# The down projection's weights are issued from GpSimd's queue instead of SyncE's

**Profile.** The page is one execution under the profiler, slowest core; times in us unless marked ns, Lnnn a source line. Parts: engine busy times, 40 slices in busy tenths (PEclk is TensorE's granted clock), DMA queues, the critical chain, the costliest instruction groups (busy, mean ns, idle before and its releaser), DMA issues.

```text
span 1456.3 us, 21194 instructions
## 1 busy us (share of the span) xinstructions
PE 1280.3 (88%) x6911; PEld 586.9 (40%) x6912; DVE 499.2 (34%) x1079; ACT 234.2 (16%) x527; POOL 41.5 (3%) x70
## 2 busy tenths in 40 slices
PE   4997999997797899678989997768979999998997
PEld 2664666664535344123333243122333444232442
DVE  2245978775415313112223132112311313111323
ACT  1122333341500011000011011000110111100101
POOL 2002000000201000000000000000000000000000
PEclk9999999998998999889999999889999999999998
DMA  9105011210264499999999999999999999999954
GB/s 297 43 15 182 26 40 32 65 33 15 88 259 184 196 369 419 417 417 417 419 418 418 417 418 418 418 419 415 418 418 419 417 416 418 419 418 417 420 224 181
DMA packets 100093, 431.82 MB, mean 297 GB/s; under 512 B 20666, under 2 KB 29173, under 8 KB 67284
## 3 DMA queue, kind: packets, MB, share of 16 engines
q1 hardware_dynamic: 98654, 429.35, 73.5%
q0 software_dynamic: 784, 1.46, 0.4%
q10 hardware_dynamic: 622, 0.59, 0.1%
HBM read 429.51 MB, written 2.23 MB: 296 GB/s over the span
## 4 chain that ended last, share of the span: by engine, by line
PE 54%; DMA 23%; SPq 12%; DVE 4%; issue 3%; ACT 2%; DVEq 2%; ACTq 1%
PE bank L524 50%; DMA arena<-in_w_gate_up_dram 22%; SPq L342 10%; PE bank L527 4%; SPq L372 2%; DVE arena L1327 1%; DMA arena<-in_w_in_dram 1%; ACT arena L1090 1%; DVEq L1607 1%; DMA arena<-in_conv_w_dram 1%; DVE arena L1330 0%; DVE m L1535 0%; DVE s L1577 0%; DVE arena L1570 0%; DVEq L1534 0%
## 5 line engine op out<-in xcount | busy, mean ns | idle before, releaser
L524 PE MATMUL bank<-arena 128*64 128x512 f32 (+9 forms) x6138 | 1187.6, 539 | 119.2 <-DMA arena<-in_w_gate_up_dram 70.9
L524 PEld LDWEIGHTS bank<-arena 128*128 128x128 f32 (+5 forms) x6138 | 505.2, 150 | 762.3 <-issue 549.2
L1330 DVE TENSOR_SCALAR arena<-bank 128x512 f32<-128x512 f32 (+3 forms) x94 | 63.0, 671 | 677.2 <-PE bank L524 667.7
L1090 ACT ACTIVATE arena<-bank 128x384 f32<-128x384 f32 (+3 forms) x246 | 114.8, 487 | 392.4 <-PE bank L524 217.2
L527 PE MATMUL bank<-cst,arena 128*128 128x128 f32 (+5 forms) x593 | 94.7, 288 | 38.1 <-DMA arena<-in_conv_w_dram 11.8
L1296 ACT ACTIVATE arena<-arena 128x512 f32<-128x512 f32 x36 | 22.7, 630 | 559.4 <-DVE arena L1330 559.4
L527 PEld LDWEIGHTS bank<-cst,arena 128*128 128x128 f32 (+5 forms) x593 | 68.4, 146 | 81.0 <-issue 50.7
L1327 DVE TENSOR_TENSOR arena<-arena,bank 128x512 f32<-128x512 f32 (+2 forms) x116 | 72.4, 677 | 22.5 <-PE bank L524 22.0
L1577 DVE TENSOR_REDUCE s<-arena 128x8 f32<-128x512 f32 x64 | 43.9, 686 | 44.5 <-ACT arena L1221 40.4
L1570 DVE SCALAR_TENSOR_TENSOR arena<-arena,cw 128x256 f32<-128x256 f32 x128 | 58.4, 496 | 1.8 <-issue 1.4
L1221 ACT ACTIVATE arena<-bank 128x512 f32<-128x512 f32 x64 | 38.3, 598 | 90.3 <-PE bank L524 89.1
(11 more groups left out here) (175 smaller groups left out, 274.8 us busy)
## 6 DMA issues: line engine op xcount, KB each, us to landing
arena<-in_w_gate_up_dram SPq DMA_DIRECT2D x96, 2048.0 KB, 21.3
arena<-in_w_down_dram SPq DMA_DIRECT2D x128, 1024.0 KB, 22.8
arena<-in_w_gate_up_dram SPq DMA_DIRECT2D x64, 1024.0 KB, 24.6
arena<-in_cache_kv_latent_dram SPq DMA_DIRECT2D x64, 128.0 KB, 2.0
arena<-in_w_in_dram SPq DMA_DIRECT2D x2, 2048.0 KB, 19.2
arena<-in_w_out_dram SPq DMA_DIRECT2D x1, 4096.0 KB, 13.3
arena<-in_w_in_dram SPq DMA_DIRECT2D x2, 1344.0 KB, 11.0
arena<-in_w_uq_dram SPq DMA_DIRECT2D x1, 1152.0 KB, 7.6
```

What stands on the lines that cost most here:

```text
L524: return pe.matmul(out, lhsT, rhs, start=a, stop=b)
L1090: return act.activation(out, in_, ACT.Copy)
L1330: return dve.tensor_scalar(out, a, s1, s2, op0, op1) if s2 is not None else dve.tensor_scalar(out, a, s1, None, op0)
```

**Starting point.**

| | before |
|---|---|
| time, median of 3 (lowest, highest) | 1459.47 us (1458.32, 1460.4) |
| profiled execution | 1458.15 us, span 1456.3 us |
| PE (TensorE matmul) busy | 1280.3 us, 88% |
| DVE, ACT, POOL busy | 34%, 16%, 3% |
| HBM read | 429.51 MB |
| queue q1 (hardware), SyncE's | 98654 packets, 429.35 MB, 73.5% of 16 engines' span |
| queue q0 (software), GpSimd's | 784 packets, 1.46 MB, 0.4% |
| down weights, 128 issues of 1024 KB | median 22.8 us from issue to landing |

**Computes.**

```python
# 32 experts, 4 per token, D_MODEL = D_EXPERT = 1024
# w_gate_up (32, 1024, 2048): 8 MB an expert; w_down (32, 1024, 1024): 4 MB an expert
logits = xt @ w_router + b_router
top_logit, top_expert = lax.top_k(logits, 4)
gates = jax.nn.softmax(top_logit, axis=-1)
...
def expert_block(args):
    xb, e = args
    gu = xb @ w_gate_up[e] + b_gate_up[e]
    gate = jnp.minimum(gu[:, :1024], 7.0)
    up = jnp.clip(gu[:, 1024:], -7.0, 7.0)
    h = (up + 1.0) * gate * jax.nn.sigmoid(1.702 * gate)
    return h @ w_down[e] + b_down[e]
```

**Modification.** GpSimd issues the four down parts of every expert on its own DMA queue, with the same waits on `dn_used`, in a loop of its own that begins once the table of items is there. Expert 0's four go out once the attention's rows are done. SyncE issues gate-up parts only and no longer waits on `dn_used`. Sizes, buffers, the arrival semaphores that TensorE waits for, and all arithmetic stay as they are.

```diff
-                elif part < 5:
+                else:
                     row = 128 * (part + 3)
                     at, arrived = R_GU + 2048 * (part + 3), f"gu_in{part}"
                     size, k, src = 2048, 1, w_gate_up[0, bass.ds(e[0], 1), row:row + 128]
-                else:
-                    u = part - 5
-                    at, arrived = R_DN + 2048 * u, f"dn_in{u}"
-                    size, k, src = 2048, 2, w_down[0, bass.ds(e[0], 1), 256 * u:256 * u + 256]
...
             sp.wait_ge(S("attn_rows"), 2)
             sp.wait_ge(S("out"), 16 * 14)
-            for part in range(9):
+            for part in range(5):
                 weights((0, 0), part)
...
-            def parts3_8(e):
+            def parts34(e):
                 begin = first_item(e[0], 1)
                 for part in (3, 4):
                     gu_free(begin, part + 3)
                     weights(e, part)
-                for u in range(4):
-                    dn_free(begin, u)
-                    weights(e, 5 + u)
...
+            def down_weights(e, u):
+                src = w_down[0, bass.ds(e, 1), 256 * u:256 * u + 256]
+                pool.dma_start(sb[:, R_DN + 2048 * u:R_DN + 2048 * u + 2048].rearrange("p (k n) -> p k n", k=2),
+                               src.rearrange("a (k p) n -> p k (a n)", p=128)).then_inc(S(f"dn_in{u}"), 16)
+            pool.wait_ge(S("attn_rows"), 2)
+            for u in range(4):
+                down_weights(0, u)
             pool.wait_ge(S("merged"), 6)
...
+            pool.wait_ge(S("table"), 1)
+            with pool.Fori(1, NE) as e:
+                begin = pool.value_load(tab[0:1, bass.ds(e + TAB_ST, 1)], min_val=1, max_val=ITEMS - 1)
+                for u in range(4):
+                    pool.wait_ge(S("dn_used"), begin * 4 + (u + 1))
+                    down_weights(e, u)
```

More of the change, by code:

```diff
@@ L365, in gu_free @@
                 sp.wait_ge(S("gu_used"), begin * KD + (k + 1))
-            def dn_free(begin, u):
-                sp.wait_ge(S("dn_used"), begin * 4 + (u + 1))
             def first_item(e, least=0):
@@ L401, in expert @@
                         parts012(other)
-                parts3_8(e)
+                parts34(e)
             sp.wait_ge(S("table"), 1)
             parts012((2, 0))
-            parts3_8((1, 1))
+            parts34((1, 1))
             expert((2, 0), (3, 1), False)
```

**Outcome.** Change in run time: +3.0%.

The kernel after takes 1504.4 us (1499.94 to 1504.94), against 1459.07 us (1458.32 to 1460.4) for the kernel before in the same comparison: 1.0303 times as long, 95% interval 1.0282 to 1.0324. The profiled execution took 1504.59 us, its span is 1502.9 us. That is 45 us slower, where 5 us were forecast, and outside the range given.

The account below looks back on a forecast made before the run. The prediction took the DMA engines as the bound from 540 to about 1400 us, at 418 GB/s. It summed 1459.5 - 3 + 10 x 0.8 = about 1464.5 us and predicted 1464 us, 8 times in 10 between 1452 and 1477 us.

Parts of the forecast that it names:

- The engines are full at 418 GB/s and the change moves the same bytes: From 540 to about 1400 us the DMA engines are full, so the stream gains only where it had holes.
- The hole at the start closes, 3 us gained: Between 520 and 535 us, without SyncE's wait for the down buffer, the hole may close: about 3 us gained.
- Down weights get ahead of the gate-up weights that TensorE waits for: With two queues, up to 4 MB of down weights land before the gate-up part TensorE waits for: 10 us.
- A lag and not a cost per expert, because the total rate stays, paid once where the stream stops setting the pace; 10 us x 0.8: The 10 us delay is paid once, at the stream's end, times 0.8 as not all down weights get ahead.
- Issuing costs GpSimd nothing that matters: GpSimd is idle where the change acts, so issuing the down weights there adds no cost that matters.
- The named way to the slower side, a software queue that feeds its bytes more slowly: GpSimd's queue feeds a third of the bytes more slowly; 1% of the 860 us stream is 9 us, so 1474 us.

**Why the prediction was wrong.**

**What set the result.** The main cause is that two queues lost the order of arrival. With both queues at work the engines give the down weights a third of the bytes (140 of 418 GB/s, packets of 4 KB beside 8 KB), so an expert's 4.19 MB take 30 us and come late: TensorE's matmuls waited 104.3 us for down weights, where before they waited 1.5 us. Meanwhile the next expert's gate-up weights landed early and unused. At an expert with two items, whose weights stay in place for 21.8 us longer, the buffers were then already nearly full and the DMA engines moved nothing at all from 740 to 750 us and from 1150 to 1160 us. Between the second and the 32nd item, 14.6 us of the stream went into weights landed too early and 29.7 us more than before into idle engines. With the same two queues and the same packets, but gate-up issued only once half of the down weights before it had landed, the kernel took 1470.6 us instead of 1504.4; with everything on GpSimd's queue in the old order it took 1461.1 us.

**Step by step.**

- "The engines are full at 418 GB/s and the change moves the same bytes": right. Where they are full they move 417 to 420 GB/s after as before.
- "The hole at the start closes, 3 us gained": half right. The three 5 us windows moved 0.6 MB more, which is 1.5 us. The stream had begun about 2 us later, though (224 against 303 GB/s from 490 to 500 us; why is not shown), and by the second item's gate-up the kernel after was 2.5 us behind (528.3 against 525.8 us).
- "Down weights get ahead of the gate-up weights that TensorE waits for": the wrong way round. That they would compete was right, but the step reckoned that the down weights would all be through before gate-up. At a third of the bytes they come last. The packet sizes could be read off beforehand: a row of `w_down` is 4 KB, one of `w_gate_up` 8 KB.
- "A lag and not a cost per expert, because the total rate stays, paid once where the stream stops setting the pace; 10 us x 0.8": this step made the size wrong. A lag is paid once only if the engines never run dry. Here they do, at both experts with two items that lie within the stream: 7.2 MiB landed too early turned into idle engines at the first, the lag then built up anew, and the second cost as much again. The rate did not stay: 14.9 and 16.8 us went unused there. The sum had 8 us for all of this, and it measured 44.3 us over the stream. The forecast treated all experts as having one item.
- "Issuing costs GpSimd nothing that matters": right. It spends 90.0 us on 128 issues and is 9% busy.
- The named way to the slower side, a software queue that feeds its bytes more slowly: not so. That queue carried 404 MB at 416 to 419 GB/s in a kernel of 1461.1 us.

**What stays open.** Making SyncE wait again as before, on freed down buffers, gave back 11 of the 45 us. Down weights in 8 KB packets gave 1464.6 us; about 8 us of the 40 gained are a faster stream (422 GB/s), and shorter holes at the two experts with two items stayed (about 9 us). Gate-up in 4 KB packets cut the wait for down weights from 104.3 to 15.2 us and still took 1510.4 us; 16 us of that are its slower stream (410 GB/s), and the 21 us of unused time that it kept are not explained. It also had SyncE issue twice as many transfers. With gate-up held until half of the down weights had landed, 10 us against the kernel before are left. TensorE's mean granted clock was 0.926 in the changed kernel and 0.953 before, and its matmuls were busy 10.2 us longer; it was 1.00 in both holes, and what it costs by itself is not shown.

**What to carry to other kernels.**

A single queue is also an order, and where the DMA engines are full, that order decides which engine starves; splitting it gave no bandwidth here (417 to 420 GB/s in the full stretches, as before) and hands the order to the engines. Here they took about one packet of 4 KB for one of 8 KB, so the transfers with the smaller rows got a third of the bytes and came last. Before calling a lag harmless, look for stretches in which buffers stay taken for longer (here, an expert with two items) and ask what the DMA engines still have to do when they begin. If two queues are wanted, let the early one wait for the landing of part of the urgent one, and leave enough under way to cover the hand-over: with 1 MB left it cost 31 us, with 2 MB 10 us.

**What the runs showed of the hardware that was not expected.**

- Row size moved the ceiling a little even at 4 to 8 KB: the full stream ran at 410 GB/s with all packets of weights at 4 KB, at 418 with down at 4 and gate-up at 8 KB, and at 422 with all at 8 KB. Over 345 MB, from the smallest to the largest, that is 345 MB / 410 GB/s - 345 MB / 422 GB/s = 24 us.
- GpSimd's software queue, with 70928 packets and 404.14 MB, was as fast as SyncE's hardware queue: 1461.1 against 1459.3 us. The Trainium skill, "DMA: Bandwidth & Descriptors", section "Issuing engines are not separate DMA queues", says that transfers run on the same 16 engines whoever issues them, and that several issuers save only issuing time. The runs agree on the bandwidth; on the time they show more, since here two issuers cost 3%.
- Handing over between two queues cost even where the engines were never idle. With gate-up held until three of the four down parts had landed, so that 1 MB was under way at each of 26 hand-overs, the windows of 10 us around two of them moved 394 and 387 GB/s at a share of 1.02. The 54 gate-up packets that began in the 2 us after their queue had stood still for 4 us took 494 ns on average and up to 1302 ns, against 309 to 316 ns elsewhere. Over the stream the 8 KB packets took 320.7 ns on average, against 314.4 in the kernel before and 314.5 with 2 MB under way. What delays them is not shown.
- An issuing instruction of SyncE's can itself take long. Within the stream the 138 of the changed kernel took 0.33 to 0.45 us each, 51 us in all; the 250 of the kernel before, with everything on SyncE's queue, took up to 7.2 us, 420 us in all. GpSimd's took 0.70 us for each 1 MB of down weights in 4 KB packets, also with everything on its queue. As that kernel took 1461.1 us without any long issue, SyncE's long issues are not what kept the kernel before fast. What makes them long is not shown.
